# One hybrid decoder step: two token groups in turn, with expert rows fetched beside the second

## The diff under test

- Tiles are 80, 128, 96, 128 and 128 tokens. Group 0 is tiles 0 and 1 (208 tokens, the 16 meta tokens among them, whose expert output is not needed), group 1 is tiles 2 to 4 (352 tokens, the sample tokens first). The order of tokens is set on the host and undone there.
- Group 0 goes through all stages up to the choice of its experts; then group 1 does. All weights of the projections come through one ring of two 2 MB chunks, and are read once for each group.
- The mLSTM goes tile by tile with a carried state `cst` in place of each tile against all keys.
- The table of 2 x 1024 floats is split in u rows and v rows. Tile 0 keeps 64 tokens, whose 8 heads lie as 2 x 4 heads on 128 partitions, so that it has 64 slots; tile 1 has 128. The 192 u rows are fetched and their dots made at set places among group 1's stages. The 192 v rows are fetched in the loop over the blocks, three for two blocks.
- The top 16 of the 256 candidate sums are sought among 64 that can be among them. The one-hots of all tiles are made on VectorE.
- The down product has tokens as output rows, and both of its operands are split as in the up product: three products. ScalarE rounds v and the gated activations; the remainder of v is formed on GpSimd, that of the activations on VectorE.
- u and v come in pairs of blocks (1 MB), gates in fours.

The diff, cut to its core:

```diff
-TR = 112
-TI = NT // TR
+R = (80, 128, 96, 128, 128)
+FSETS = (NF, SLOTS)          # 64, 128
+RING = 6
+U_BEFORE = (108,)
+U_SAMPLE = 5
...
             def down(...)        # TensorE
-                for d, t0, m, bank, col in PIECES:
-                    last = nc.tensor.matmul(ps[:, bank, col:col + m], vb[q][:, d * 128:(d + 1) * 128], hd[q % 2][:, t0:t0 + m],
-                                            start=(first and col == 0), stop=last_block, skip_group_check=True)
+                for i in GROUPS[1]:
+                    for a, b in ((hh, vh), (hh, vl), (hl, vh)):
+                        for half in range(2):
+                            last = nc.tensor.matmul(ps[0:R[i], 2 * slot(i) + half, :], a[p][:, local(i)],
+                                                    b[p][:, half * 512:(half + 1) * 512], ...)
...
+            for m in range(NZ[0]):           # TensorE, order of stages
+                projection(0, ...)
+            token_transposes(0); queries(0); query_transposes(0); forget_sums(0)
+            attention(0)
+            for i in GROUPS[0]:
+                ml_tile(i)
+            mixed(0); output(0); expert_queries(0)
+            for m in range(NZ[1]):
+                projection(1, ...)
+            token_transposes(1); queries(1); query_transposes(1); sample_query_transposes(); forget_sums(1)
+            attention(1); old_states()
+            for i in GROUPS[1]:
+                ml_tile(i)
+            new_states(); sample_attention(); mixed(1); output(1); expert_queries(1); gate_products()
+            up(0, 1, None)
+            up(1, 2, None)
+            eight(0, first=True)
...
-            for n in range(2 * SLOTS):       # GpSimd
-                nc.gpsimd.indirect_dma_start(ring[n % RING].rearrange("p a d -> p (a d)"), None, euv, ...)
+            u_fetches(0, U_BEFORE[0] + RING)
...
+            def low_v(b):
+                pool.wait_ge(s["vh_done"], b + 1)
+                nc.gpsimd.tensor_tensor(vl[b % 2], vraw[b // 2 % 2][:, b % 2, :], as32(vh[b % 2]), ALU.subtract)\
+                    .then_inc(s["vl_done"], 1)
+            for b in range(NK):
+                if b == RING * 2 // 3:
+                    low_v(0)
+                if b >= RING * 2 // 3:
+                    low_v(b - RING * 2 // 3 + 1)
+                fetch(n, vr, 1, b)
+                n += 1
+                if b % 2 == 0:
+                    fetch(n, vr, 0, b // 2)
+                    n += 1
...
+            choose(0)                        # VectorE
+            choose(1)
+            token_norms(1)
+            dots(0, 30)
+            rotate_queries(1); sample_queries(); forget_gates(1)
+            dots(30, 60)
+            attention(1, 60)                 # one dot for each of 24 heads of tiles
+            old_states()
+            for i in GROUPS[1]:
+                ml_tile(i)
+                dots(at, at + 8)
+            new_states()
+            for b in range(SB):
+                sm_max(b); sm_diag(b); sm_shift(b); sm_out(b - 1)
+                dots(at, at + U_SAMPLE)
+            output(1)
+            for q0 in range(0, 16, 4):
+                dots(...)                    # 11 each
+                for i in GROUPS[1]:
+                    best_keys(i, q0)
+            choose(ST)
+            for i in GROUPS[1]:
+                onehots(i)
+                if i + 1 < TI:
+                    choose(i + 1)
...
+            def eight(j, ...):               # VectorE, the loop, one block:
+                    gated(...); low_u(...); low_hidden(...)
+                    add_rows(j, k, 1, ...)
+                    if q % 2 == 0:
+                        add_rows(j, k, 0, ...)
```

More of the change, by code:

```diff
@@ L17 @@
 SB, SS = 8, 4
+NMETA = 16
 NPR = 528
 NT = NS + NPR
-TR = 112
-TI = NT // TR
+R = (80, 128, 96, 128, 128)
+T = (0, 80, 208, 304, 432)
+TI = len(R)
 ST = 2
[L23 to L26, removed]
+S0 = T[ST]
+GROUPS = ((0, 1), (2, 3, 4))
+G0 = (0, 208)
+GW = (208, 352)
+LAST = (63, 127, 95, 127, 127)
+NF = 64
 NH, NOPE, ROPE, VD = 8, 64, 32, 64
@@ L239, in build @@
[L239 to L248, removed]
-        vb = [view(SC + n * D, D) for n in (2, 3, 8, 9)]
@@ new lines, in build @@
+        nst, numT = small(MH, SB), small(MH, NS)
+        tsum = small(PH)
+        pick = small(3, SLOTS)
+        hid = view(HID, TI, D)
+        lnv = view(LNV, 2, D)
+        hT = [view(HTA, KD, GW[0]), view(HTB, KD, GW[1])]
+        olT = [view(HTA, NH, GW[0]), view(HTB, NH, GW[1])]
+        tt = view(TT0, 2, NT)
+        z0 = view(Z0, TI, Z0W)
+        wuk, wuv = view(WQ, 4, 128), view(WQ + 512, NH * VD)
+        WQB = WQ + 1024
+        wqb = view(WQB, 2, 768)
+        cqT = [view(ZONE, 2, GW[g]) for g in range(2)]
@@ new lines, in build, with __init__ @@
+        mkT = [view(MK0, MH, GW[g]) for g in range(2)]
+        mqT = [view(MQ0, MH, GW[g]) for g in range(2)]
+        zk, zv, zo = (view(ZK0 + n * 3 * 512, 3, 512) for n in range(3))
+        wring = view(XB, 2, KD, 512)
+        pqT = view(PQ0, 2, GW[1])
+        xm = [view(XM0, KD, GW[g]) for g in range(2)]
+        skT = view(SK0, 16, NK)
+        class Attention:
+            def __init__(self, at, g):
+                w, n, k = GW[g], len(GROUPS[g]), MASKW[GROUPS[g][-1]]
+                self.qn = view(at, 4, w)
+                self.its = view(at, MH, DH)
+                at += 4 * w
+                self.ct = at
+                self.qr = view(at, 2, w)
+                at += 2 * w
+                self.qrk = view(at, n, NH * ROPE)
+                at += n * NH * ROPE
+                self.ql = view(at, NH, w)
+                at += NH * w
+                self.s = [view(at + m * k, k) for m in range(3)]
+                at += 3 * k
+                m = 128 * (GROUPS[g][-1] + 1)
+                self.pt = view(at, 2, m)
+                at += 2 * m
+                self.dg, self.w, self.pm = (view(at + m * 512, 512) for m in range(3))
+                self.h = view(at + 1536, MH, DH)
+                self.vw = view(at + 2048, MH, DH)
+                self.vws = [view(at + 1536 + 512 * m, MH, DH, rows=NS) for m in range(2)]
+                self.kp4 = view(at, n, 4, ROPE)
+                self.junk = view(at + 384, 384)
+                self.rt = view(at + 768, 4, n * 16)
+                self.rq = view(at + 1024, 4, NH, 16)
+                self.qrc = view(at + 1536, NH, 4, ROPE, rows=NS)
+                self.end = at + 2560
@@ new lines, in build @@
+        att = [Attention(FB, 0), Attention(XB, 1)]
+        assert att[0].end <= HTA and att[1].end <= SK0
+        ct = view(att[1].ct, MH * SB, DH)
+        qs = view(WQB, SB, NH * SS)
+        qrz = view(WQB + 256, SB, 4, NH * SS)
+        numi = view(ZONE, MH, DH, rows=NS)
+        CA = PAGES * RECORD
+        cach = [view(at, PAGES, RECORD) for at in (SK0 - CA, MK0, XB)]
+        SA = XB + 1408 + MH * SB * DH
+        SM = MK0 + CA
+        assert SA + 2048 <= SK0 - CA and SM + 4 * NS + 2 * 544 <= ZK0 + 2 * 3 * 512
@@ L259, in build @@
+        SCE = ZONE + 6144
+        uraw = [view(at, 2, D) for at in (HTB, ZONE)]
+        vraw = [view(ZONE + at, 2, D) for at in (2048, 4096)]
+        ab = view(HTB + 2048, 2, GW[1])
+        gt = [view(XB + 4096 + p * NCH * 4 * CH, NCH, 4, CH) for p in range(2)]
+        assert SCE + D <= ZT
         placed = [BODY]
@@ new lines, in _ @@
+            with sp.Fori(0, NK // 8 - 1) as j:
+                for q in range(8):
+                    refill(j, q)
+            for q in range(0, 4, 2):
+                sp.wait_ge(s["ul_done"], NK - 8 + q + 2)
+                load_u(NK // 2 - 2 + q // 2, q // 2)
+                sp.wait_ge(s["vl_done"], NK - 8 + q + 2)
+                load_v(NK // 2 - 2 + q // 2, q // 2)
+            sp.wait_ge(s["f_done"], 2 * sum(FSETS))
+            sp.wait_ge(s["y_ps"], NK)
+            sp.dma_start(ring[0][0:NF, :], hid[NF:128, 0, :]).then_inc(s["acc_in"], 16)
@@ new lines, in query_transposes @@
+            def query_transposes(g):
+                for i in GROUPS[g]:
+                    n = slot(i)
+                    pe.wait_ge(s["rot_done"], i + 1)
+                    if n >= 2:
+                        pe.wait_ge(s["qrt_done"], i - 1)
+                    for m in range(2):
+                        last = nc.tensor.transpose(ps[:, 4 + n % 2, m * R[i]:(m + 1) * R[i]], att[g].qrk[0:R[i], n, m * 128:(m + 1) * 128],
+                                                   ident[0:R[i], 0:R[i]])
+                    last.then_inc(s["qrt_ps"], 1)
@@ L649, in _, with attention @@
-            pe.wait_ge(s["wsp_done"], 1)
-            for i in range(TI):
+            def attention(g):
+                pe.wait_ge(s["q_done"], QB[g] + NQ[g])
+                pe.wait_ge(s["qrt_done"], GROUPS[g][-1] + 1)
+                pe.wait_ge(s["cs_ready"], g + 1)
+                if g == 1:
+                    pe.wait_ge(s["qs_ready"], 1)
+                j0, j1 = GROUPS[g][0] * NH, (GROUPS[g][-1] + 1) * NH
+                for j in range(j0, j1 + 3):
```

(264 more changed lines are left out.)

2111 lines of the change are left out of this document (1029 added, 1082 removed).

## What the kernel has to compute

```python
q = einsum('nd,de->ne', x, w_pq).reshape(n, 8, 2, 128)
s = einsum('nhpc,hpkc->nhpk', q, sub_keys)            # 2 x 128 keys per head
sv, si = top_k(s, 16)
cand = sv[:, :, 0, :, None] + sv[:, :, 1, None, :]    # 16 x 16 sums
cv, ci = top_k(cand, 16)
experts = e1 * 128 + e2                               # 8 heads x 16 of 16,384 experts
g = softmax(cv)
act = gelu(einsum('nhkd,nd->nhk', expert_u[experts], x))
out = einsum('nhk,nhkd->nd', g * act, expert_v[experts])
```

## Baseline

| | |
|---|---|
| median, lowest, highest of three runs | 2724.01, 2717.64, 2726.57 us |
| span of the profiled execution (on the page) | 2692.5 us |
| TensorE busy | 2078.7 us, 77% |
| VectorE busy | 1467.3 us, 54% |
| ScalarE busy | 588.0 us, 22% |
| GpSimd busy | 455.7 us, 17% |
| moved by DMA | 481.62 MB, 179 GB/s |

### Profiler output for the unedited kernel

One profiled execution on the slowest core, in us unless ns is written; L12 is line 12 of the kernel. 1 busy time (PEld: TensorE's weight loads), 2 busy tenths in 40 slices (PEclk: granted clock), 3 DMA queues, 4 the chain that ended last, 5 costly groups with the idle time before them and its releaser, 6 DMA issues.

```text
span 2692.5 us, 28081 instructions
## 1 busy us (share of the span) xinstructions
PE 2078.7 (77%) x9401; PEld 1643.5 (61%) x9401; DVE 1467.3 (54%) x3498; ACT 588.0 (22%) x1209; POOL 455.7 (17%) x325
## 2 busy tenths in 40 slices
PE   7998995888899913366477869898878887888875
PEld 3455563877649713355366657777667676677664
DVE  3003335311132999898355646676576665666566
ACT  1114223100101116694011111111112111221111
POOL 0000000111000000000222313333333232234230
PEclk9997686555599966668798989999889899899987
DMA  5100020332303200203999999999999999999994
GB/s 181 70 18 1 1 67 1 112 100 71 141 14 118 86 16 1 110 13 163 290 268 266 260 257 293 313 316 298 289 283 286 283 296 294 317 306 297 279 275 111
DMA packets 115692, 481.62 MB, mean 179 GB/s; under 512 B 13505, under 2 KB 46962, under 8 KB 83922
## 3 DMA queue, kind: packets, MB, share of 16 engines
q0 software_dynamic: 35840, 244.34, 33.2%
q1 hardware_dynamic: 79778, 236.37, 27.3%
HBM read 453.61 MB, written 27.06 MB: 179 GB/s over the span
## 4 chain that ended last, share of the span: by engine, by line
DMA 39%; PE 35%; DVE 14%; ACT 7%; issue 3%; SPq 1%; DVEq 0%; POOL 0%; ACTq 0%; POOLq 0%
DMA hi<-eu 34%; PE ps L799 5%; PE ps L470 4%; PE ps L835 3%; PE ps L827 3%; PE ps L769 3%; DVE ul L1474 2%; DMA gates<-hi 2%; PE ps L729 2%; ACT hi L1047 2%; ACT hi L874 2%; DVE hi L1564 2%; PE ps L557 2%; ACT uh L874 1%; PE ps L556 1%
## 5 line engine op out<-in xcount | busy, mean ns | idle before, releaser
L1142 POOL DMA_INDIRECT hi<-euv,lo x256 | 420.9, 1644 | 1548.0 <-DVE lo L1579 864.2
L835 PE MATMUL ps<-hi 128*128 128x336 f32 (+2 forms) x2304 | 603.5, 416 | 44.0 <-DVE hi L1588 43.8
L835 PEld LDWEIGHTS ps<-hi 128*128 128x128 f32 x2304 | 421.9, 190 | 216.3 <-DVE hi L1588 47.5
L827 PE MATMUL ps<-xh,uh 128*128 128x336 f32 x1024 | 361.3, 353 | 232.7 <-DVE ul L1474 191.8
L1474 DVE TENSOR_TENSOR ul<-hi,uh 128x1024 fp32r<-128x1024 f32 x128 | 156.2, 1221 | 492.2 <-ACT uh L874 492.0
L827 PEld LDWEIGHTS ps<-xh,uh 128*128 128x128 f32 x1024 | 211.7, 207 | 240.5 <-DVE ul L1474 165.6
L827 PE MATMUL ps<-xl,uh 128*128 128x336 f32 x1024 | 344.8, 337 | 0.0
L827 PE MATMUL ps<-xh,ul 128*128 128x336 f32 x1024 | 342.7, 335 | 0.0
L1564 DVE CUSTOM_DVE_ANT_0 hi<-hi 112x1024 f32<-112x1024 f32 x256 | 306.4, 1232 | 43.4 <-DMA hi<-euv,lo 43.2
L874 ACT ACTIVATE uh<-hi 128x1024 fp32r<-128x1024 f32 x128 | 135.1, 1057 | 825.9 <-DMA hi<-eu 825.7
L874 ACT ACTIVATE hi<-ps 128x512 f32<-128x512 f32 (+12 forms) x301 | 174.6, 599 | 315.1 <-PE ps L799 110.7
(11 more groups left out here) (267 smaller groups left out, 2236.8 us busy)
## 6 DMA issues: line engine op xcount, KB each, us to landing
hi<-eu SPq DMA_DIRECT2D x128, 512.0 KB, 15.6
hi<-ev SPq DMA_DIRECT2D x128, 512.0 KB, 16.6
hi<-gates SPq DMA_DIRECT2D x64, 336.0 KB, 22.2
gates<-hi SPq DMA_DIRECT2D x3, 6272.0 KB, 20.1
hi<-w_pq SPq DMA_DIRECT2D x8, 2048.0 KB, 7.7
hi<-w_in SPq DMA_DIRECT2D x5, 2048.0 KB, 8.0
hi<-cache SPq DMA_DIRECT2D x64, 144.0 KB, 2.7
hi<-cache POOLq DMA_DIRECT2D x64, 144.0 KB, 2.9
```

The source lines that it names most:

```text
L827: last = nc.tensor.matmul(ps[:, 7, 0:GW[1]], a[p][:, k * 128:(k + 1) * 128], b[:, k, :], start=(k == 0 and b is xh and a is uh), stop=(k = ...
L835: last = nc.tensor.matmul(ps[:, bank, col:col + m], vb[q][:, d * 128:(d + 1) * 128], hd[q % 2][:, t0:t0 + m], start=(first and col == 0), ...
L1142: nc.gpsimd.indirect_dma_start(ring[n % RING].rearrange("p a d -> p (a d)"), None, euv, bass.IndirectOffsetOnAxis(idxs[:, i, k:k + 1], 0)) ...
```

## Forecast, written ahead of the run

DMA was taken to bound the expert loop before, TensorE after; 2724 less a loop gain of 270 plus an opening 200 longer gave 2654, predicted as 2655 us, range 2520 to 2800, chance of faster 0.62.

## Measured

The edit saved 6.0% of the run time.

The kernel after takes 2552.64 us (median of 4 runs, 2548.43 to 2556.29), against 2720.82 us before in the same measurement (2688.89 to 2726.57). The ratio is 0.940, 95% interval 0.934 to 0.946: 168 us less, where 69 less were forecast. The two profiled executions have spans of 2549.4 and 2692.5 us, 143 us apart.

A forecast was written before the change was run, and what follows sets the result against it.

The forecast's parts named there:

- DMA holds the loop before: Expert loop before: DMA sets about 10.5 us per block, TensorE could do 8.2; cutting about 1 MB of 3 makes TensorE the limit.
- A block takes 8.4 us with losses: Expert loop after: up 3.9 us plus down about 4.1 is 8.0, put at 8.4; 1,075 us against 1,345, gain 270.
- the 0.4 us of losses for each block: Expert loop after: 8.0 us raised to 8.4 because VectorE's rest and GpSimd's subtraction stand close below TensorE.
- the scaling by columns: Down product: 18 products of 512 columns, scaled from 24 of 336 in 3.7 us, claimed about 4.1 us per block.
- its first long wait at 1320 us: Start of the expert phase before, as the prediction counted it: first long expert wait at 1320 us, last products near 2664.
- The opening gets 200 us longer: Everything before the expert phase: u dots, one-hots and serial work, less savings, make it about 200 us longer.
- 110 us exposed: Opening, beside the second group: of 236 us of VectorE for 192 u dots, 110 us not hidden by other work.
- All the rest: Opening besides u dots: one-hots another 55 us, first group's serial chain some 100, key search and chunkwise tiles give back 65.
- the one-hots on VectorE: Opening: all one-hots made on VectorE cost 171 us against 115, another 55 us.
- GpSimd, the fetches and VectorE get in each other's way: Strongest slower case: a block takes 9.4 us, the opening loses 230, about 2810 us in all; chance of slower 0.31.
- Three rounded products for down: Down product in the expert loop: 18 products of 512 columns, about 4.1 us per block.

## Looking back

### Why the prediction was right in its direction and wrong in its size

**The main cause.** The kernel got faster because its expert loop went from DMA's pace to TensorE's: 128 blocks in 1034 us in place of 1394. TensorE's own work for a block hardly changed, from 8.23 us at its fastest before to 8.05, which is 23 of these 360 us; the rest is waiting for loads that went away. The change holds two things that each lift this limit alone. With only half of each row fetched (4 KB in place of 8 KB, still for 112 partitions), the kernel before takes 2369.1 us in place of 2664.6. With whole rows, but each fetch bringing rows for 128 partitions in place of 112, it takes 2376.6 us in place of 2692.8, although 14% more bytes are fetched, and the loop moves 402 GB/s where it had moved 293. So the bytes were not a limit in themselves: the form of the fetch had made them dear. The kernel after fetches for 128 partitions too, since its tiles are laid out so, and it has in addition moved half of the fetched bytes out of the loop. With two more plain loads of 416 KB per block put into the loop after, it took 2563.0 us, 10 more. How the 360 us are shared out between the form and the bytes inside the change was not measured.

**"DMA holds the loop before; the change takes about 1 MB of 3 MB out of each block."** Right that DMA held it, and right that fewer fetched bytes are enough to free it. Incomplete as to why: bytes were counted, and the form of the fetch was given no price. In the stretch from 1800 to 2000 us a fetched MB took 57 us of engine time and a plain one 51 before. With 128 partitions it is 39 and 42. The full share of DMA was true; the rate was not a constant.

**"A block takes 8.4 us with losses, 1,075 us against 1,345, a gain of 270."** This is the step that failed: the loop gained 360 us. Of the 90 us between, 41 are the 0.4 us of losses for each block, which did not come: 128 blocks took 1034 us. DMA stands at 0.68 and VectorE at 0.62 of the time there, and TensorE without gaps is granted its full clock, 1.00 (2.4 GHz), where it was granted 0.92 while it waited for loads. TensorE's work was priced well, with a slip inside: 8.0 us were summed and the pitch is 8.05, but the scaling by columns that was used for down gives 4.2 us and not the 4.1 that was written (4.15 was measured). The other 50 us are where the loop before was counted from: its first long wait at 1320 us, while its first product is at 1270. They stand in the opening too and cancel in the sum. Counted as the prediction did, the loop gained 310 us where 270 were forecast, and the opening lost 168 where 200 were forecast: 143 us in all between the two profiled executions, where 70 were forecast. Both errors went the same way. The remaining 25 of the 168 us lie in the kernel before, whose profiled execution (a span of 2692.5 us) was faster than its median of 2720.8.

**"The opening gets 200 us longer."** It is 218 us longer to the first product, and 168 by the prediction's own count, so 32 less than forecast; this is the second, smaller part of the miss, and errors of both signs stand in it. The dots and fetches beside the second group were put at 110 us exposed and measured 149, by the kernel after without them, 2403.5 us. They were priced as work of VectorE, but ahead of the second group's attention (388 to 503 us) the issuing of the fetches on GpSimd makes 46.8% of the chain of waits, their landing 16.1% and the dots 4.3%. All the rest was put at 90 us and came to 69, or 19 by the prediction's count. It is the order of the groups, the one-hots on VectorE (173.5 us by their two rows, 171 forecast), the tiles with a carried state and the key search of the second group together; they were not told apart.

**"GpSimd, the fetches and VectorE get in each other's way, and a block takes 9.4 us."** They do get in each other's way, and it costs nothing here. A row sum of 1024 floats takes VectorE 1.28 us with GpSimd free of the subtraction and 1.99 us with it beside. With the subtraction on VectorE the kernel takes 2555.2 us and the blocks the same 1034 us. The Trainium skill, page "SBUF — State Buffer", section "Who interferes with whom", says that a VectorE instruction with two SBUF inputs contends with a GpSimd instruction that reads SBUF. By that rule, the trace agrees: the row sums have two such inputs and the subtraction reads SBUF.

**Three rounded products for down.** The forecast of about 4.1 us a block was right. With plain float32 in their place the kernel takes 2672.0 us in its one run, 119 more than the kernel after and within the times of the kernel before in that measurement (2618.8 to 2734.7). So without this step most of the gain would have been lost. Most of what it saves is what the new order of operands costs: down took 4.53 us a block before, takes 5.15 us in the new order in plain float32, and 4.15 us with the three products.

**What stays open.** Why 112 partitions are dearer was not taken apart. The packets show how it looks: the median packet of an 8 KB row took 462 ns with 112 partitions and 313 ns with 128; with 4 KB rows, in the kernel after with more loads, it took 220 and 159 ns, and the fastest packets took 159 ns there with 112 partitions too. The size of the effect depends on what else fills DMA: with half rows for 112 partitions and the missing bytes put back as plain loads the kernel before took 2489.6 us, between the 2369.1 us without these loads and the 2692.8 us of whole rows. And putting the 112 partition form into the loop after, with more loads beside, cost 77 us (2563.0 to 2640.0, one run each); the fetched rows there were 4 KB, one and a half fetches per block. The form of the fetch without more loads was not tried in the kernel after.

**What it means for the change.** The new order and the work moved ahead made the opening 218 us longer, and the loop paid it back. The kernel before with 128 partition fetches alone is 176 us faster than the kernel after (2376.6 against 2552.6 us, in two measurements; 0.890 and 0.940 of the kernel before in each).

### What to carry to other kernels

Before a loop that fills the DMA engines is rebuilt to move fewer bytes, work out what one MB costs each queue (share x engines x time over MB) and compare it with another stretch or another kernel: 57 against 39 us per MB was a form of fetch to mend, not a limit. Try the fetch with all 128 partitions first, even if 16 of the rows are thrown away. And count what an overlap costs where it is placed: a run of 60 dots ahead of the attention left TensorE busy 21 us of 100, and it went at the pace of its fetches, not of its dots.

### What the runs showed of the hardware

- A row fetched for 112 partitions cost 57 us of engine time per MB, for 128 partitions 39 us, and it makes the plain loads beside it dearer too: 51 us per MB against 42, in kernels that differ only in the 16 more rows of each fetch.
- DMA moved 402 GB/s in that loop over 200 us, at a share of 1.00, beside TensorE busy for 199.3 of the 200 us.
- Three products of rounded values were cheaper than one float32 product of the same shape: 4.15 against 5.15 us for a block.
- GpSimd's subtraction of 128 x 1024 floats took 2.97 us beside VectorE, and stretched VectorE's row sums from 1.28 to 1.99 us; moving it to VectorE changed VectorE's busy time in 200 us from 124.9 to 128.9 us.
